# Moving expert e+2's pick behind one more k tile of expert e in a mixture-of-experts loop

**Profile.** One profiled execution on the slowest core, in us unless ns is written; L12 is line 12 of the kernel. 1 busy time (PEld: TensorE's weight loads), 2 busy tenths in 40 slices (PEclk: granted clock), 3 DMA queues, 4 the chain that ended last, 5 costly groups with the idle time before them and its releaser, 6 DMA issues.

```text
span 2739.0 us, 29219 instructions
## 1 busy us (share of the span) xinstructions
PE 2520.5 (92%) x10970; PEld 1867.0 (68%) x10970; DVE 1833.0 (67%) x2580; ACT 1378.6 (50%) x1896; POOL 94.7 (3%) x52
## 2 busy tenths in 40 slices
PE   5998879988968999999999999999989999997989
PEld 3453334567856777777777777777768978775667
DVE  5347854655557888888888888888884265626563
ACT  3432233432334666666666676666754452325572
POOL 0000000000010000000000000000120000000000
PEclk8988888999979999999999999999999999999999
DMA  7310010155347999999999999999992333222220
GB/s 243 93 62 0 0 62 24 44 169 179 125 149 274 362 354 365 359 360 360 357 366 357 359 364 352 364 360 361 405 364 85 100 108 93 77 93 84 63 76 31
DMA packets 197125, 575.44 MB, mean 210 GB/s; under 512 B 14793, under 2 KB 114249, under 8 KB 161713
## 3 DMA queue, kind: packets, MB, share of 16 engines
q1 hardware_dynamic: 176720, 516.55, 51.5%
q10 hardware_dynamic: 13344, 31.77, 3.1%
q0 software_dynamic: 6912, 25.17, 2.9%
HBM read 552.99 MB, written 20.47 MB: 209 GB/s over the span
## 4 chain that ended last, share of the span: by engine, by line
PE 82%; DVE 9%; ACT 4%; DMA 3%; issue 2%; ACTq 0%; DVEq 0%; POOLq 0%
PE bank L139 19%; PE bank L1879 12%; PE bank L1884 12%; PE bank L1881 12%; PE bank L472 7%; PE bank L1906 4%; PE bank L147 2%; PE bank L2945 2%; PE bank L1398 2%; PE bank L1399 2%; PE bank L1400 2%; PE bank L1892 1%; PE bank L432 1%; PE bank L1159 1%; DVE work L999 1%
## 5 line engine op out<-in xcount | busy, mean ns | idle before, releaser
L1996 DVE TENSOR_TENSOR rounded_ring<-ring,rounded 128x1024 fp32r<-128x1024 f32 x448 | 522.2, 1219 | 28.6 <-ACT rounded L1990 24.3
L1879 PE MATMUL bank<-rounded 128*128 128x512 f32 x1408 | 455.9, 405 | 2.9 <-ACT rounded L1990 2.9
L1990 ACT ACTIVATE rounded<-ring 128x1024 fp32r<-128x1024 f32 x448 | 438.9, 1061 | 2.5 <-DMA ring<-in_w_dn 2.4
L1881 PE MATMUL bank<-rounded 128*128 128x512 f32 x1408 | 435.7, 391 | 0.0
L1879 PEld LDWEIGHTS bank<-rounded 128*128 128x128 f32 x1408 | 260.8, 189 | 78.8 <-issue 19.6
L1881 PEld LDWEIGHTS bank<-rounded 128*128 128x128 f32 x1408 | 265.2, 188 | 57.3
L1996 DVE TENSOR_TENSOR rounded_end<-work,rounded 128x1024 fp32r<-128x1024 f32 x256 | 296.0, 1217 | 1.5 <-ACT rounded L1990 1.5
L1884 PE MATMUL bank<-rounded_ring,rounded 128*128 128x512 f32 x896 | 277.6, 391 | 4.1 <-DVE rounded_ring L1996 4.1
L1990 ACT ACTIVATE rounded<-work 128x1024 fp32r<-128x1024 f32 x256 | 250.2, 1059 | 6.7 <-DMA work<-in_w_dn 6.7
L139 PE MATMUL bank<-h_hi,w_hi 128*128 128x512 f32 x512 | 210.0, 410 | 15.1 <-DVE h_lo L2677 9.8
L2642 DVE TENSOR_TENSOR w_lo<-ring,w_hi 128x1024 fp32r<-128x1024 f32 x100 | 117.9, 1220 | 142.6 <-ACT w_hi L2633 142.6
(11 more groups left out here) (411 smaller groups left out, 4023.8 us busy)
## 6 DMA issues: line engine op xcount, KB each, us to landing
ring<-in_w_gu SPq DMA_DIRECT2D x192, 1024.0 KB, 6.4
work<-in_w_gu SPq DMA_DIRECT2D x64, 1024.0 KB, 5.3
work<-in_w_dn SPq DMA_DIRECT2D x64, 1024.0 KB, 6.8
ring<-in_w_dn SPq DMA_DIRECT2D x64, 1024.0 KB, 6.7
ring<-in_a_w_in SPq DMA_DIRECT2D x24, 1024.0 KB, 5.2
ring<-in_w_in SPq DMA_DIRECT2D x20, 1024.0 KB, 5.4
work<-in_w_ada SPq DMA_DIRECT2D x18, 1024.0 KB, 5.0
expert_rows<-work ACTq DMA_DIRECT2D x31, 512.0 KB, 6.2
```

The costliest lines, as they stand in the source:

```text
L1879: pe.matmul(bank[:, :], lo, w_hi[:, n * 512:(n + 1) * 512], start=first, stop=False)
L1881: pe.matmul(bank[:, :], hi, w_hi[:, n * 512:(n + 1) * 512], start=False, stop=False)
L1990: act.activation(e_w_hi[h % E_HALVES], w, ACT.Copy).then_inc(S["e_hi"], 1)
L1996: dve.tensor_tensor(w_lo, w, e_w_hi[h % E_HALVES].bitcast(F32), ALU.subtract).then_inc(S["e_lo"], 1)
```

**Timings so far.**

| | before |
|---|---|
| median of 3 runs | 2740.53 us (2737.07 to 2742.45) |
| the profiled execution, its own time | 2740.76 us |
| its span | 2739.0 us |
| TensorE matmuls busy | 2520.5 us (92%) |
| VectorE busy | 1833.0 us (67%) |
| ScalarE busy | 1378.6 us (50%) |
| share of TensorE in the chain that ended last | 82% |

**Task.**

```python
def _moe(h, w_router, b_router, w_gu, b_gu, w_dn, b_dn):
    logits = (hf @ w_router + b_router)
    top_val, top_idx = lax.top_k(logits, TOP_K)
    gates = jax.nn.softmax(top_val, axis=-1)
    ...
    def run_block(args):
        toks, e = args
        xb = h_pad[toks]                    # the tokens of expert e, up to 128 in a block
        gu = xb @ w_gu[e] + b_gu[e]         # 1024 -> 2048
        g, u = gu[:, :D_EXPERT], gu[:, D_EXPERT:]
        g = jnp.minimum(g, SWIGLU_LIMIT)
        u = jnp.clip(u, -SWIGLU_LIMIT, SWIGLU_LIMIT)
        act = (u + 1.0) * (g * jax.nn.sigmoid(SWIGLU_ALPHA * g))
        return act @ w_dn[e] + b_dn[e]      # 1024 -> 1024
    ...
    out = out * row_gate[:, None]
    y = jax.ops.segment_sum(out, row_tok, num_segments=T + 1)[:T]
```

**Change tried.** On TensorE the pick of expert e+2 now stands behind the two halves of k tile 4 and ahead of tiles 5 to 7; on VectorE the reading of the pick stands behind the lower parts of the two halves of k tile 5 (parts 8 and 9 of 14) and ahead of the rest. The order in which turns and picks take their banks, and all else, stays.

```diff
@@ pe_experts
                 if e + 1 < E:
                     pe_turn_tokens(pe, e + 1)
+                pe_up(pe, e, 4, 5)
                 if e + 2 < E:
                     pe_pick(pe, e + 2)
-                pe_up(pe, e, 4, DK)
+                pe_up(pe, e, 5, DK)
                 if e:
                     pe_down(pe, e - 1)
@@ dve_experts
                 if e + 1 < E:
                     dve_turned_tokens(dve, e + 1)
+                dve_lower(dve, up_parts(e, 8, 10))
                 if e + 2 < E:
                     dve_index(dve, e + 2)
-                dve_lower(dve, up_parts(e, 8, UP_HALVES))
+                dve_lower(dve, up_parts(e, 10, UP_HALVES))
                 if e:
                     dve_lower(dve, down_parts(e - 1, 0, 4))
```

**Effect.** The edit saved 1.3% of the run time.

| | before | after |
|---|---|---|
| median | 2739.16 us (2737.07 to 2742.45, 4 runs) | 2704.11 us (2702.58 to 2707.21, 4 runs) |
| ratio | | 0.987 (95% interval 0.9857 to 0.9883) |
| span of the profiled execution | 2739.0 us | 2700.6 us |

The kernel is faster by 35.1 us between the medians; the ratio's interval, taken of 2739.16 us, is a gain of 32.0 to 39.2 us. 29.5 were forecast, and 2704.1 us lies just at the low end of the stated range (2704 to 2723).

What follows compares the result with a forecast made beforehand. TensorE was taken to bound the experts' loop, busy 36.90 of each 37.93 us. A gain of 1.0 us for each of 30 experts, a little eaten in the first, gave 2740.5 - 29.5 = 2711 us, between 2704 and 2723.

Steps and rivals of the forecast that it cites:

- the one named: At each expert's pick, TensorE idles 1.04 us until VectorE has read the PSUM bank the pick takes; 28.0 us over 27 experts.
- The first term: In the experts' loop, filling the wait at the pick gains 1.0 us for each of 30 experts, 30 us.
- the slower first pair behind the pick: First matmul pair after the pick takes 0.71 us against 0.62 elsewhere, as a restart after an idle array; should vanish.
- The second mis-sized term: Expert 0, first in the loop: its gain of 1.0 us is "perhaps a little eaten"; 29.5 us is subtracted, not 30.
- the first lower part of tile 5: VectorE's reordered work in each expert: TensorE wants this part near 1326.9, when it has been there for 0.8 us.
- strongest doubt: DMA engines, 0.95 busy at 366 GB/s, may not feed a 36.9 us period; ScalarE then waits for weights, about 2740 us.

**Why the prediction was right in its mechanism and too small in its sum.**

**The cause was the one named.** In the loop over the experts TensorE sets the time, and once in each expert it stood at the pick (the small matmuls that choose a later expert's tokens), whose PSUM bank VectorE was still reading. The change lets TensorE do the two halves of k tile 4 in that time. That the wait for the bank is the cause is shown: with the pick put into another, idle bank and no instruction moved on any engine, the kernel took 2708.2 us, 0.9883 of before (0.9867 to 0.99), and one expert's period fell from 37.96 to 36.75 us; with the whole change it is 36.77 us and 2704.1 us. The Trainium skill's "Perfetto Trace Analysis", section "Optimization Strategy", says that consistent bubbles on the engine that should be saturated can mean that there isn't enough SBUF or PSUM for the next tile. Here it was so: the gap of 1.04 us came in each of 27 experts, and another bank closed it.

**The first term was mis-sized: "1.0 us for each of 30 experts".** It measured 1.18 us: the 28 periods of experts 2 to 29 went from 37.96 to 36.77 us each, 33.2 us where 28 had been reckoned. The step that failed was to take the idle time in the profile for the cost of the wait. Idle time counts from the modelled end of the last turn (1.03 us behind the turns' start), but matmuls are pipelined, and without the wait the next matmul starts 0.80 us behind the turns' start, 0.23 us before that end. Start to start, the pick's start 2.07 us behind the turns becomes a matmul after 0.80 us: 1.27 us. With the pick in an idle bank the same count comes out by itself: the pick's start fell from 2.07 to 0.87 us behind the turns, 1.20 us, and the period fell by 1.20 us too. The Trainium skill's "Perfetto Trace Analysis", section "Tensor Engine Instruction (MATMUL, LD_WEIGHTS)", has the end of a matmul as an estimate of the profiler; the 0.23 us by which a matmul starts ahead of such an end in this trace agree with that.

**A small part of the argument was wrong the other way.** The prediction held that the slower first pair behind the pick (0.71 us instead of 0.62) was a restart after idling and would vanish. It comes without any idling, behind the turns and again behind the pick: the next pair starts 0.54 to 0.55 us later where 0.45 is usual, twice in each expert now instead of once. That gives back 0.09 us: 1.27 - 0.09 = 1.18, as measured.

**The second mis-sized term was the first expert.** The prediction let its gain be "perhaps a little eaten" and took 0.5 us off. It gained 4.2 us between its turns and its bias matmuls in place of 1. There the pick waited 2.04 us, not 1.04, and TensorE's clock was low as well. The timelines of TensorE, before and then after the change:

```profile
829.66 1.91 PE L147 MATMUL bank<-con,work 128*128 128x128 f32 x8
833.60 0.26 PE L139 MATMUL bank<-work 128*128 128x2 bf16 x4 [2.04 <-DVE rounded L2018]
833.73 1.20 PE L1879 MATMUL bank<-rounded 128*128 128x512 f32 x2
834.73 1.05 PE L1881 MATMUL bank<-rounded 128*128 128x512 f32 x2
...
839.00 0.73 PE L1879 MATMUL bank<-rounded 128*128 128x512 f32 x2
```

```profile
830.17 1.91 PE L147 MATMUL bank<-con,work 128*128 128x128 f32 x8
831.73 1.20 PE L1879 MATMUL bank<-rounded 128*128 128x512 f32 x2
832.73 0.81 PE L1881 MATMUL bank<-rounded 128*128 128x512 f32 x2
833.38 0.63 PE L1884 MATMUL bank<-rounded_end,rounded 128*128 128x512 f32 x2
...
835.24 0.25 PE L139 MATMUL bank<-work 128*128 128x2 bf16 x4
```

From the turns' start to the first matmul behind them or the pick it was 3.94 us and is 1.56, 2.4 us of gain. The six pairs that come next took 833.73 to 839.00, 5.27 us, nearly all at the lower of the two levels of the clock (1.2 GHz: pairs 0.85 us apart instead of 0.45); after the change they take 831.73 to 835.24, 3.51 us, 1.8 us less. The granted clock in the eighth column (us; busy PE, PEld, DVE, ACT, POOL; clock, DMA share, GB/s), before and then after:

```profile
825.00:835.00 10.00, 6.51 (x22) 4.05 (x22) 9.70 (x14) 4.06 (x7) 0.33 (x1) 0.70 0.54 217
835.00:845.00 10.00, 10.00 (x36) 8.02 (x36) 6.21 (x6) 2.87 (x4) 1.34 (x1) 0.79 0.62 216
```

```profile
825.00:835.00 10.00, 8.55 (x29) 5.69 (x27) 9.32 (x12) 3.54 (x6) 0.00 (x0) 0.83 0.59 234
835.00:845.00 10.00, 9.91 (x46) 7.44 (x44) 6.74 (x9) 3.40 (x5) 1.68 (x1) 1.00 0.81 303
```

The clock was low at the turns in both, behind single matmuls with waits of 0.16 to 0.6 us between them; after the longer wait it stayed low for longer. In the Trainium skill's "TensorE: Matmul & The Clock Gate", section "What's actually happening", the gate goes by how busy the engine has been recently; that agrees with these rows, 6.51 us busy of the first 10 and then a clock of 0.79 before, 8.55 and then 1.00 after. With the change in expert 0 alone the same stretch took 14.58 us in place of 17.71, and in every trace without the long wait it took 13.4 to 14.6, against 17.7 in the two with it. So some 3 to 4 us are this wait's own, while how much of it is clock differs from trace to trace. In the next expert 0.7 us was missing of the ordinary gain (0.50 instead of 1.18); the granted clock there was 0.89 where it had been 0.95.

**The rest agreed or was given back.** The prediction had VectorE read the pick later, so that the first lower part of tile 5 would be there 0.8 us before TensorE wanted it; it was 0.7 us. This second half of the change is needed: with only TensorE's pick moved the kernel took 2729.8 us, since VectorE then waits for the pick before it makes that part. With only VectorE's reading moved it took 2739.0 us, as before. The prediction's strongest doubt was that the DMA engines could not feed the shorter period. That did not come true in the steady loop: their share rose from 0.95 to 0.98 or 0.99 at some 370 GB/s, and TensorE never stood. The Trainium skill's "DMA: Bandwidth & Descriptors", section "Where 436 GB/s comes from", has about 358 GB/s as a core's limit at HBM, its half of what two cores share, and 435 as that of the fabric; this core moved 372 GB/s over a millisecond, above the first and below the second. In the last expert, however, TensorE did stand again. Waits after the change from 1940 to 1982 us (total, times, longest), and the busy times of that stretch:

```profile
ACT rounded L1991 <- DMA work<-in_w_dn: 4.2, 3, 3.1
...
DVE rounded_end L1997 <- ACT rounded L1991: 2.6, 1, 2.6
...
PE bank L1884 <- DVE rounded_ring L1997: 1.4, 2, 1.0
```

```profile
1940.00:1980.00 40.00, 38.59 (x164) 29.18 (x163) 37.37 (x36) 27.12 (x31) 15.52 (x1) 1.00 1.02 403
```

The last expert before the change:

```profile
1975.00:2015.00 40.00, 40.00 (x173) 31.03 (x171) 37.99 (x36) 27.32 (x32) 6.32 (x4) 1.00 1.02 415
```

ScalarE waited 3.1 us for weights, VectorE 2.6 us for ScalarE, and TensorE twice for VectorE's lower parts. The last expert took 37.65 us where it had taken 35.64: 2.0 us of the gain given back in this trace, and 1.0 with the pick in its own bank (36.65). With only one half of the change, or with the change in expert 0 alone, the last expert took 35.66 to 35.70. So the loss stands in the two kernels with the short period, in one trace each. Why the weights came late there is not shown. The rate alone doesn't explain it: before the change the DMA engines moved 415 GB/s at a share of 1.02 in the same expert, and though ScalarE waited 5.7 us for weights in all, TensorE did not stand.

**The account.** Experts 2 to 29 gained 33.2 us, expert 0 gained 4.2 and expert 1 gained 0.5, and the last two gave back 2.1: 35.8 us, against 35.1 between the medians and 29.5 forecast. The other 2.6 us between the two spans lie ahead of and behind the loop, where nothing was changed; the stretch behind the loop took 719.5 to 726.1 us in the six traces of this study, in no order that goes with what was changed.

**What to carry to other kernels.**

Where the engine that sets the time waits for the reader of a buffer, put independent work of that engine into the gap, and move the consumer's read by as much, or the consumer will stand where the producer stood; another buffer does the same without any order being touched. Price such a wait on TensorE from start to start, against a place where the same two kinds of matmul follow each other without a wait, rather than by the idle time in brackets. Look at the first pass of a loop by itself: it had twice the wait here, and a low clock beside it.

**What the runs showed of the hardware that was not expected.**

A matmul behind another kind (128x128 turns in float32, the bf16 pick) holds up the pair that follows by 0.09 us even when nothing waits: 0.54 to 0.55 us from first to second pair where 0.45 is usual. The DMA engines' rate and share don't tell by themselves whether TensorE will be fed: at 372 GB/s and 0.99 in the steady loop after the change, and at 415 GB/s and 1.02 in the last expert before it, TensorE never stood; at 403 GB/s and 1.02 in the last expert after it, it stood for 1.4 us.
